# The second half of x asked for behind the second head of keys, in four transfers; a later block of constants, a later gate table, and two modulation products moved

## The chip, the cores and the metric

The kernel runs on the 8 cores of one Trainium2 chip. Each core executes the same program on its own 1024 tokens: cores 0 to 3 take four sequences of 256 tokens each of the prompt, cores 4 to 7 take one sequence of 1024 tokens each of the sample. Nothing is exchanged between the cores. The metric is the device time in microseconds (us) of the slowest core; lower is better. All weights are read from HBM by every core.

## The reference, cut to what matters

Two layers of a diffusion trunk, width 1024. Per layer:

```
sh1, sc1, ga1, sh2, sc2, ga2 = split(silu(c) @ w_ada[l] + b_ada[l], 6)      # the modulation, 6 x 1024
h    = rms_norm(x, g1) * (1 + sc1) + sh1
proj = h @ w_in                       # 11 groups of 256 columns
a, uv, p, r = split(proj)             # conv 512, gMLP 512, pooling 256, retention 6 x 256 (qf kf qb kb v g)
y    = concat(conformer_conv(a), chunk_gmlp(uv), multiscale_pool(p), retention(r))   # 4 x 256
x    = x + ga1 * (y @ w_out)
h    = rms_norm(x, g2) * (1 + sc2) + sh2
x    = x + ga2 * ((silu(h @ w_gate) * (h @ w_up)) @ w_ffn_out)               # inner width 2816
```

Retention rotates queries and keys (axial RoPE), forms chunk scores of 128 tokens under a decay mask, and carries a 64x64 state per head and direction. A last rms_norm follows the second layer. Outputs: the two activations and the final retention states of the prompt.

## The kernel before, in words

The activations lie transposed in SBUF, as 8 tiles of 128 features (kt 0 to 7) by two halves of 512 tokens. The tile `xT_sb` holds x in float32, `hT` the normalised and modulated input in bfloat16. Every projection is a unit of 8 matmuls of 128x128 by 128x512 that accumulate in one PSUM bank.

The order on every engine is written out by hand, one function per engine and stage (`pe_...`, `act_...`, `dve_...`, `pool_...`), and engines wait for each other on counted semaphores. A `Sig` is a semaphore whose marks are numbered; a `Ring` is a set of PSUM banks that are taken in turn.

Weights come in chunks of up to 1 MB (as bfloat16; HBM holds them as float32, and the transfer casts them). The order of the chunks is the list in `_chunk_order`: four chunks of `w_ada` (modulation), then `rk` (keys), `rq` (queries), `pool`, `vv` (values), three more of `w_ada` (chunks 4, 5, 6 of layer 0), `conv`, `dg` and so on. GpSimd's queue (POOL) issues them in that order in `pool_load`, each one as soon as its slot of SBUF is free; `rk` and `rq` are each issued as four transfers, one per head (`head_in[0][h]` for keys, `head_in[1][h]` for queries). Two blocks of bfloat16 constants (`spbf`) are issued between them: 256 columns with the identity and the rotation matrix after the fourth chunk, and 2560 columns (`conv_pw`, `wsT`, `pool_bd`; 640 KB) right behind the four heads of `rq`.

SyncE's queue (SP, function `sync`, L1546 and on) issues x and the float32 tables: 189 small columns, the rotary factors, the first half of x in two transfers of 1 MB, then, once the fourth chunk of `w_ada` has landed, the second half of x in two transfers of 1 MB, then, once the last head of queries has landed, the remaining 1280 columns of tables, then the retention state s0.

The first layer starts like this. TensorE computes four modulation products (`pe_mod`, L464, 32 small matmuls each), one per chunk of `w_ada`, and the sum of squares for the first half (`pe_stats`, L472). Then `pe_heads` works through 16 units, u = 0 to 15: u 0 to 3 are the four heads of keys and u 4 to 7 the four heads of queries, both on the first half of the tokens; u 8 to 15 repeat them on the second half. Each unit is a projection (L483), and the rotation of unit u-1 (L489, one matmul) follows the projection of unit u. VectorE multiplies each unit by the rotary factors (L1187, L1188), ScalarE copies it out (L879) once the rotation matmul of this unit is done.

Unit 8 is the first that needs `hT` of the second half. That is made while units 0 to 7 run: ScalarE squares the eight tiles of x (`act_sq`, L831), four behind unit 1 and four behind unit 2; VectorE adds the squares in pairs (`dve_pairs`, L1139); TensorE sums them over the features (`pe_stats`) behind unit STATS_AT[0] = 4; ScalarE forms the reciprocal root (`act_rs`, Ln at L840, Exp at L843); GpSimd (L1489) and VectorE (L1149) scale the tiles and ScalarE adds the shift and writes `hT` (`act_shift`, L851). The PE is fed tile by tile in unit 8 (`fine=True`).

Behind unit 14 stands the modulation product of chunk 4 of `w_ada`; `pe_pool_proj` (four units of the pooling branch) follows unit 15 and ends with the product of chunk 5; `pe_values` (L536, eight units) has the key transposes (L527) behind its units 0 to 3 and the product of chunk 6 behind unit 6. Each product is fetched from PSUM by VectorE in `dve_mod_fin` (L1107, L1109). In layer 1 the same three places hold chunks 7, 8 and 9. The values that these products give are used by the output projection and the feed-forward only.

## Time and profile before

| what | value |
|---|---|
| median of 3 runs | 832.84 us (831.11 to 834.34) |
| the profiled execution's own time | 832.41 us |
| span of its slowest core (core 5) | 830.4 us |
| spans of the eight cores | 825.0 to 830.4 us |
| PE busy, of core 5's span | 760.4 us (92%) |
| DVE, ACT, POOL busy | 391.1, 313.2, 130.6 us |
| HBM read | 190.84 MB, 236 GB/s over the span |

The span runs from the first to the last instruction of a core; the profiled time is 2.0 us more than the span of the slowest core. The slices of the page show the PE idle or nearly so in the first two (of 20.8 us each), then busy at nine tenths for almost all of the rest; the 16 DMA engines are fully busy from the start to about 120 us and rarely after that. What the change touches lies in the first 130 us, and in the same places of layer 1 for the modulation products.

### The profile page before, as it was taken

The numbers are of one execution on the slowest core, as the hardware profiler recorded it, in microseconds if no ns is written. First come the engines' busy times: TensorE is split into PE (matmuls) and PEld (weight loads), VectorE is DVE, ScalarE is ACT, GpSimd is POOL, SyncE is SP. The second block draws the span as 40 slices with busy tenths as digits, with TensorE's granted clock in tenths as the row PEclk, the third lists the DMA queues.
The fourth block names the chain that finished last, engine by engine and source line by source line (L and its number), as shares of the span: only waits on it lengthen the run. The fifth ranks groups of instructions, "written<-read, shape, count | busy, mean of one in ns | idle before, by whom it ended". The sixth has DMA issues, their size and how long they took to land.

```text
span 829.9 us, 13500 instructions; the slowest of 8 cores (825.0 to 830.4 us)
## 1 busy us (share of the span) xinstructions
PE 760.4 (92%) x4800; PEld 350.8 (42%) x4800; DVE 391.1 (47%) x637; ACT 313.2 (38%) x531; POOL 130.6 (16%) x162
## 2 busy tenths in 40 slices
PE   0278999899999999999999999889999999999994
PEld 0123445444444444444444454534344444444441
DVE  4336465677464646532237565666744111121144
ACT  3255454777711111131235336586921111111211
POOL 1214431201011010011124070300100000011110
PEclk9689999999999999999999999999999999999998
DMA  9999991787979999459998983380974434249993
GB/s 177 162 204 185 169 166 44 108 148 132 151 122 156 153 150 158 71 80 150 153 143 135 157 141 77 50 154 29 147 133 76 78 75 86 36 70 142 152 194 134
DMA packets 33310, 104.73 MB, mean 126 GB/s; under 512 B 2272, under 2 KB 3040, under 8 KB 32736
## 3 DMA queue, kind: packets, MB, share of 16 engines
q0 software_dynamic: 28928, 92.22, 69.9%
q1 hardware_dynamic: 4320, 11.67, 4.5%
q8 instruction: 41, 0.67, 0.3%
q14 instruction: 21, 0.17, 0.1%
HBM read 190.84 MB, written 5.24 MB: 236 GB/s over the span
## 4 chain that ended last, share of the span: by engine, by line
PE 78%; DMA 6%; DVE 6%; issue 4%; ACT 3%; POOL 2%; DVEq 0%; ACTq 0%; SPq 0%; POOLq 0%
PE ps L483 46%; PE ps L792 18%; PE ps L761 4%; DMA wring<-w_ada 4%; PE ps L536 3%; DMA xT_sb<-xT 2%; DVE ntmp L1149 1%; DVE xT_sb L1376 1%; PE ps L613 1%; PE ps L489 1%; PE ps L472 1%; PE ps L464 1%; DVE xT_sb L1155 1%; ACT sqb L831 1%; ACT L1058 1%
## 5 line engine op out<-in xcount | busy, mean ns | idle before, releaser
L483 PE MATMUL ps<-hT,wring 128*128 128x512 bf16 x1984 | 447.4, 383 | 10.7 <-DMA wring<-w_rq 3.5
L483 PEld LDWEIGHTS ps<-hT,wring 128*128 128x128 bf16 x1984 | 193.0, 98 | 250.2 <-issue 28.6
L792 PE MATMUL ps<-arena,wring 128*128 128x512 bf16 x704 | 152.6, 379 | 0.0
L1385 DVE TENSOR_TENSOR arena<-ps,arena 128x512 bf16<-128x512 f32 x88 | 60.8, 691 | 170.5 <-PE ps L483 166.2
L1058 ACT ACTIVATE arena<-ps 128x512 f32<-128x512 f32 x88 | 52.5, 597 | 225.7 <-PE ps L483 225.7
L1376 DVE SCALAR_TENSOR_TENSOR xT_sb<-ps,mod,xT_sb 128x512 f32<-128x512 f32 x64 | 48.0, 750 | 130.4 <-PE ps L792 109.9
L792 PEld LDWEIGHTS ps<-arena,wring 128*128 128x128 bf16 x704 | 68.9, 98 | 83.1
L831 ACT ACTIVATE sqb<-xT_sb 128x512 bf16<-128x512 f32 x80 | 46.6, 621 | 124.3 <-DVE xT_sb L1376 110.4
L761 PE MATMUL ps<-yTm,wring 128*128 128x512 bf16 x256 | 57.7, 379 | 1.8 <-ACT yTm L996 1.8
L1125 DVE CUSTOM_DVE_ANT_0 yTm<-yTm,arena,sp_sb 128x1024 bf16<-128x1024 bf16 x44 | 54.6, 1277 | 0.0
L1481 POOL DMA_DIRECT2D wring<-w_ffo x32 | 22.9, 714 | 190.0 <-PE ps L792 98.8
L1481 POOL DMA_DIRECT2D wring<-w_ffi x22 | 15.8, 717 | 206.1 <-PE ps L483 142.6
L851 ACT ACTIVATE hT<-ntmp,mod 128x512 bf16<-128x512 f32 x54 | 36.7, 713 | 28.0 <-DVE mod L1109 14.6
L1149 DVE SCALAR_TENSOR_TENSOR ntmp<-xT_sb,modA,rs_n 128x512 f32<-128x512 f32 x54 | 40.8, 796 | 7.2 <-ACT rs_n L843 5.7
L761 PEld LDWEIGHTS ps<-yTm,wring 128*128 128x128 bf16 x256 | 24.8, 98 | 32.3 <-issue 2.7
L464 PE MATMUL ps<-wring,silu_c 128*32 128x128 bf16 x192 | 5.4, 280 | 35.1 <-DMA wring<-w_ada 35.1
L1187 DVE TENSOR_TENSOR arena<-ps,arena 128x512 bf16<-128x512 f32 x32 | 22.0, 688 | 24.2 <-PE ps L483 24.2
L879 ACT ACTIVATE arena<-ps 128x512 bf16<-128x512 f32 x32 | 19.0, 593 | 33.5 <-PE ps L489 33.5
L536 PE MATMUL ps<-wring,hT 128*128 128x512 bf16 x128 | 29.6, 379 | 0.0
L1319 DVE TENSOR_TENSOR arena<-ps,dmaskT 128x512 bf16<-128x512 f32 x32 | 20.6, 685 | 14.2 <-PE ps L596 14.1
L1139 DVE TENSOR_TENSOR sqb<-sqb 128x512 bf16<-128x512 bf16 x40 | 16.1, 420 | 21.1 <-ACT sqb L831 21.1
L1481 POOL DMA_DIRECT2D yTm<-w_ada x15 | 10.8, 722 | 80.3 <-PE ps L483 80.3
(150 smaller groups left out, 572.1 us busy)
## 6 DMA issues: line engine op xcount, KB each, us to landing
wring<-w_ffi POOLq DMA_DIRECT2D x22, 1024.0 KB, 10.3
wring<-w_ffo POOLq DMA_DIRECT2D x32, 704.0 KB, 8.2
yTm<-w_ada POOLq DMA_DIRECT2D x15, 1024.0 KB, 11.9
wring<-w_ada POOLq DMA_DIRECT2D x6, 1024.0 KB, 21.7
wring<-w_dg POOLq DMA_DIRECT2D x4, 1088.0 KB, 20.4
xT_sb<-xT SPq DMA_DIRECT2D x4, 1024.0 KB, 14.6
wring<-w_wo POOLq DMA_DIRECT2D x4, 1024.0 KB, 17.4
yT<-xT_sb SPq DMA_DIRECT2D x16, 256.0 KB, 4.5
```

The lines of the kernel that those rows point to most:

```text
L483: ins = e.matmul(pst[:], lhsT=wv_kt(kt), rhs=hT[:, kt, HS[half]], start=(kt == 0), stop=(kt == 7))
L536: ins = e.matmul(pst[:], lhsT=hT[:, kt, c * 128:(c + 1) * 128], rhs=wv[:, kt, :], start=(kt == 0), stop=(kt == 7))
L761: ins = e.matmul(pst[:], lhsT=wv[ct // 4][:, kt, (ct % 4) * 128:(ct % 4 + 1) * 128], rhs=yT[:, kt, HS[half]], start=(kt == 0), stop=(kt == 7))
L792: ins = e.matmul(pst[:], lhsT=wv[:, j, :], rhs=act[:, j, HS[half]], start=(j == 0), stop=(j == 21))
L831: e.activation(out=sqb[:, kt, :], in_=xT[:, half, kt, :], func=AF.Square).then_inc(sq_done.mark(l, w, half, kt), 1)
L851: e.activation(out=hT[:, kt, HS[half]], in_=ntmp[:, kt % 4, :], func=AF.Identity, bias=mod_l[l][:, 24 * w + kt:24 * w + kt + 1], scale=mod ...
L1058: e.activation(out=sgt[:, n % 2, :], in_=big.of('G', l, j, half)[:], func=AF.Silu).then_inc(big.by_act.mark('G', l, j, half), 1)
L1125: ins = e.tensor_tensor_reduce(out=wv[:, q, :], in0=wv[:, q, :], in1=silu_row, scale=1.0, scalar=spc('b_fm', 48 * l + cc * 4 + q), op0=ALU ...
L1149: e.scalar_tensor_tensor(out=ntmp[:, kt % 4, :], in0=xT[:, half, kt, :], scalar=modA_l[l][:, 8 * w + kt:8 * w + kt + 1], in1=rs_n[:, half, ...
L1376: e.scalar_tensor_tensor(out=xT[:, half, ct, :], in0=pst[:], scalar=mod_l[l][:, gate + ct:gate + ct + 1], in1=xT[:, half, ct, :], op0=ALU. ...
L1385: e.tensor_tensor(out=act[:, j, HS[half]], in0=big.of('Up', l, j, half)[:], in1=sgt[:, n % 2, :], op=ALU.mult).then_inc(big.by_dve.mark('U ...
L1481: e.dma_start(out=homes[slot_of[i]][:, 0:n], in_=d_w[name[0]][_chunk_row(name)], max_dma_last_dim=8192).then_inc(slot_in[slot_of[i]].mark( ...
```

## The change

Six edits:

1. SP asks for the second half of x once the second head of keys has landed (`head_in[0][1]`), no longer once the fourth chunk of `w_ada` has. It comes in four transfers of two tiles (1024 columns, 512 KB) instead of two of four tiles (2048 columns, 1 MB). Each has its own semaphore.
2. ScalarE squares the tiles 0 and 1 behind unit 2, 2 and 3 behind unit 3, and 4 to 7 behind unit 4 (before: 0 to 3 behind unit 1, 4 to 7 behind unit 2). VectorE adds the first pair behind unit 3 and the other three behind unit 4 (before: two each behind units 2 and 3). The sum on TensorE and the root on ScalarE come behind unit 5 (`STATS_AT`, 5 instead of 4).
3. The 2560 columns of constants are issued behind the chunk `conv` instead of behind `rq`. TensorE waits for them at the first gate product instead of at the first key transpose.
4. The 512 columns of `gb_tab` are split off the tables and asked for once the second step of the retention state is done. VectorE waits for them at the first gate.
5. The modulation product of chunk 4 (7 in layer 1) stands at the end of the pooling projections instead of behind unit 14.
6. That of chunk 5 (8 in layer 1) stands behind the fourth unit of the values instead of at the end of the pooling projections. VectorE fetches it behind the four key products, ahead of the four query products.

The core of the diff:

```
-STATS_AT = (4, 1)
+STATS_AT = (5, 1)
@@ pe_heads
                 if u == STATS_AT[l]:
                     pe_stats(e, l, 0, 1)
-                if u == 14:
-                    pe_mod(e, l, 4 + 3 * l)
@@ pe_pool_proj
-            pe_mod(e, l, 5 + 3 * l)
+            pe_mod(e, l, 4 + 3 * l)
@@ pe_key_transpose
                 e.wait_ge(*qk_copied(l, 15))
-                e.wait_ge(sb_in.sem, sb_in.at())
@@ pe_values
                 if c < 4:
                     pe_key_transpose(e, l, c)
+                if c == 3:
+                    pe_mod(e, l, 5 + 3 * l)
@@ act_heads
-                if l == 0 and u in (1, 2):
-                    for kt in range(4 * u - 4, 4 * u):
+                if l == 0:
+                    for kt in {2: (0, 1), 3: (2, 3), 4: (4, 5, 6, 7)}.get(u, ()):
                         act_sq(e, 0, 0, 1, kt)
@@ dve_heads
-                if l == 0 and u in (2, 3):
-                    dve_pairs(e, 0, 0, 1, 4 * u - 8, 4 * u - 6)
+                if l == 0 and u in (3, 4):
+                    dve_pairs(e, 0, 0, 1, *((0,) if u == 3 else (2, 4, 6)))
@@ gpsimd
-                elif chunks[i] == ('rq', 0):
+                elif chunks[i] == ('conv', 0):
                     e.dma_start(out=sb[:, 0:rope_cols], in_=d_bf[:, 0:rope_cols]).then_inc(sb_in.mark(), 16)
@@ sync
-            e.wait_ge(*w_here(('ada', 0, FIRST_MODS[3])))
-            for k in range(2):
-                e.dma_start(out=xT[:, 1, 4 * k:4 * k + 4, :], in_=d_x[1, k].rearrange("p (kt t) -> p kt t", kt=4)).then_inc(x_in[1][k].mark(), 16)
+            e.wait_ge(head_in[0][1].sem, head_in[0][1].at(0))
+            for k in range(4):
+                e.dma_start(out=xT[:, 1, 2 * k:2 * k + 2, :], in_=d_x[1, k // 2].rearrange("p (kt t) -> p kt t", kt=4)[:, k % 2 * 2:k % 2 * 2 + 2]).then_inc(
+                    x_in[1][k].mark(), 16)
             e.wait_ge(head_in[1][3].sem, head_in[1][3].at(0))
-            e.dma_start(out=sp[:, small_cols:NS], in_=d_sp[:, small_cols:NS]).then_inc(tab_in.mark(), 16)
+            e.dma_start(out=sp[:, tab_cols:NS], in_=d_sp[:, tab_cols:NS]).then_inc(tab_in.mark(), 16)
@@
                 for i in (1, 3, 5, 7):
                     e.wait_ge(*step_done(l, i))
+                    if (l, i) == (0, 1):
+                        e.dma_start(out=sp[:, small_cols:tab_cols], in_=d_sp[:, small_cols:tab_cols]).then_inc(gb_in.mark(), 16)
```

How the instructions stand. On SP, near the start of the program, before:

```order
L1551 DMA xT_sb<-xT 128x2048 x2
L1554 DMA xT_sb<-xT 128x2048 [waits slot_in3]
L1554 DMA xT_sb<-xT 128x2048
L1556 DMA sp_sb<-sp 128x1280 [waits head_in1_3]
L1562 DMA arena<-s 128x256
```

and now (`slot_in3` is the fourth chunk of `w_ada`, `head_in0_1` the second head of keys, `head_in1_3` the last head of queries):

```order
L1556 DMA xT_sb<-xT 128x2048 x2
L1559 DMA xT_sb<-xT 128x1024 [waits head_in0_1]
L1559 DMA xT_sb<-xT 128x1024 x3
L1562 DMA sp_sb<-sp 128x768 [waits head_in1_3]
L1568 DMA arena<-s 128x256
```

Four transfers of half the columns stand where two stood, behind another wait; the tables behind them are shorter by 512 columns.

On ACT, from the copies of the first units to the root of the second half, before (L879 copies a unit out, L831 squares a tile of x, L840 and L843 form the root):

```order
L879 ACTIVATE arena<-ps 128x512 x2
L831 ACTIVATE sqb<-xT_sb 128x512 x4
L879 ACTIVATE arena<-ps 128x512
L831 ACTIVATE sqb<-xT_sb 128x512 x4
L879 ACTIVATE arena<-ps 128x512
L835 ACTIVATE tab_w<-ones_bf 128x1
L840 ACTIVATE rs_n<-ps 128x512
L843 ACTIVATE rs_n<-rs_n 128x512
```

and now (L882 copies, L834 squares, L843 and L846 form the root):

```order
L882 ACTIVATE arena<-ps 128x512 x3
L834 ACTIVATE sqb<-xT_sb 128x512 x2
L882 ACTIVATE arena<-ps 128x512
L834 ACTIVATE sqb<-xT_sb 128x512 x2
L882 ACTIVATE arena<-ps 128x512
L834 ACTIVATE sqb<-xT_sb 128x512 x4
L838 ACTIVATE tab_w<-ones_bf 128x1
L843 ACTIVATE rs_n<-ps 128x512
L846 ACTIVATE rs_n<-rs_n 128x512
```

The last four squares moved from behind the third copy to behind the fifth, directly ahead of the root.

## Rows read from the trace of the kernel before

**Rows 1.** The cores: span and mean granted clock.

```profile
core 1: 829.9 us, clock 0.977
...
core 5: 830.4 us, clock 0.977
```

**Rows 2.** PE on core 5: start, us, engine, line, op, count [idle before, releaser].

```profile
51.43 3.35 PE L483 MATMUL ps<-hT,wring 128*128 128x512 bf16 x8 [2.95 <-DMA wring<-w_rk]
...
55.65 1.89 PE L483 MATMUL ps<-hT,wring 128*128 128x512 bf16 x8 [0.66 <-DMA wring<-w_rq]
...
65.23 0.81 PE L483 MATMUL ps<-hT,wring 128*128 128x512 bf16 x3
...
69.86 0.38 PE L483 MATMUL ps<-hT,wring 128*128 128x512 bf16 x1 [0.24 <-ACT hT L851]
...
84.27 0.63 PE L464 MATMUL ps<-yTm,silu_c 128*32 128x128 bf16 x32 [2.16 <-DMA yTm<-w_ada]
84.83 3.33 PE L483 MATMUL ps<-hT,wring 128*128 128x512 bf16 x8
```

**Rows 3.** ACT on core 5, same columns: squares, root, last shift.

```profile
55.59 2.19 ACT L831 ACTIVATE sqb<-xT_sb 128x512 bf16<-128x512 f32 x4
...
59.61 0.63 ACT L843 ACTIVATE rs_n<-rs_n 128x512 f32<-128x512 f32 x1
...
69.01 0.71 ACT L851 ACTIVATE hT<-ntmp,mod 128x512 bf16<-128x512 f32 x1
```

**Rows 4.** SP's queue on core 5, same columns.

```profile
39.22 0.83 SPq L1554 DMA_DIRECT2D xT_sb<-xT  x2
61.32 0.33 SPq L1556 DMA_DIRECT2D sp_sb<-sp  x1
61.69 0.63 SPq L1562 DMA_DIRECT2D arena<-s  x1
```

**Rows 5.** Transfers issued at 39.2; at 39 to 40.2: KB, median us to landing.

```profile
xT_sb<-xT SPq DMA_DIRECT2D x1, 1024.0 KB, 11.6
...
xT_sb<-xT SPq DMA_DIRECT2D x2, 1024.0 KB, 13.8
```

**Rows 6.** Second key head, issued at 22.8.

```profile
wring<-w_rk POOLq DMA_DIRECT2D x1, 256.0 KB, 20.6
```

**Rows 7.** Tables and s0, issued at 61.32 and 61.69.

```profile
sp_sb<-sp SPq DMA_DIRECT2D x1, 640.0 KB, 12.0
...
arena<-s SPq DMA_DIRECT2D x1, 128.0 KB, 14.7
```

**Rows 8.** Packets of the whole execution, and of SP's queue (q1).

```profile
DMA packets 33310, 104.73 MB, mean 126 GB/s; under 512 B 2272, under 2 KB 3040, under 8 KB 32736
...
q1 hardware_dynamic: 4320, 11.67, 4.5%
```

**Rows 9.** Core 5 in stretches: PE, PEld, DVE, ACT, POOL busy, PEclk, DMA share, GB/s.

```profile
35.00:39.00 4.00, 0.00 (x0) 0.00 (x0) 2.76 (x5) 2.56 (x4) 0.42 (x1) 0.50 1.00 158
...
45.00:50.00 5.00, 3.49 (x17) 1.31 (x14) 3.59 (x6) 1.19 (x2) 0.00 (x0) 1.00 1.02 245
```

**Rows 10.** Core 1: ACT squares; PE's clock from 72 to 84 us.

```profile
57.47 2.19 ACT L831 ACTIVATE sqb<-xT_sb 128x512 bf16<-128x512 f32 x4 [2.78 <-DMA xT_sb<-xT]
...
72.00:84.00 12.00, 12.00 (x51) 5.13 (x50) 7.08 (x11) 4.79 (x11) 0.72 (x1) 0.89 1.04 173
```

**Rows 11.** Constants issued at 29.4; modulation chunk 7 issued at 89.45.

```profile
spbf_sb<-spbf POOLq DMA_DIRECT2D x1, 640.0 KB, 35.7
...
ntmp<-w_ada POOLq DMA_DIRECT2D x1, 1024.0 KB, 27.3
```

**Rows 12.** Core 5, PE at chunk 7's product; DVE at the state's first step.

```profile
121.11 0.63 PE L464 MATMUL ps<-ntmp,silu_c 128*32 128x128 bf16 x32
...
114.90 0.42 DVE L1227 TENSOR_TENSOR arena<-arena,ps 128x256 f32<-128x256 f32 x1 [2.13 <-PE ps L554]
```

**Rows 13.** Modulation chunk 4, issued at 41.7 to 42.1.

```profile
yTm<-w_ada POOLq DMA_DIRECT2D x1, 1024.0 KB, 42.3
```

More of the change, by code:

```diff
@@ L372, in _emit @@
         tab_in = Sig(prog, "tab_in", 16)
+        gb_in = Sig(prog, "gb_in", 16)
         sb_in = Sig(prog, "sb_in", 16)
         rope_in = Sig(prog, "rope_in", 16)
-        x_in = [[Sig(prog, "x_in%d_%d" % (half, kt), 16) for kt in range(2)] for half in range(2)]
+        x_in = [[Sig(prog, "x_in%d_%d" % (half, kt), 16) for kt in range(2 + 2 * half)] for half in range(2)]
         cs_in = Sig(prog, "cs_in", 16)
@@ L708, in pe_gate @@
         def pe_gate(e, l, ti, half):
+            if (l, ti, half) == (0, 0, 0):
+                e.wait_ge(sb_in.sem, sb_in.at())
             pst = duo.take(e, 'gate', l, ti, half)
@@ L818, in x_ready @@
             if l == 0 and w == 0:
-                e.wait_ge(x_in[half][kt // 4].sem, x_in[half][kt // 4].at())
+                part = kt // (2 if half else 4)
+                e.wait_ge(x_in[half][part].sem, x_in[half][part].at())
             elif w == 1:
@@ L1188, in dve_heads @@
                 e.tensor_tensor(out=pst[:], in0=pst[:], in1=cosT[:, HS[half]], op=ALU.mult).then_inc(qk_rot.mark(l, u), 1)
-                if l == 0 and u in (2, 3):
-                    dve_pairs(e, 0, 0, 1, 4 * u - 8, 4 * u - 6)
+                if l == 0 and u in (3, 4):
+                    dve_pairs(e, 0, 0, 1, *((0,) if u == 3 else (2, 4, 6)))
                 if u in SCALE_DVE[l]:
                     dve_scale(e, l, 0, 1, SCALE_DVE[l][u])
-                if u == 14:
-                    dve_mod_fin(e, l, 4 + 3 * l)
             if l == 0:
@@ L1198, in dve_keys_queries @@
         def dve_keys_queries(e, l):
-            dve_mod_fin(e, l, 5 + 3 * l)
+            dve_mod_fin(e, l, 4 + 3 * l)
             kdv = kdec[:].rearrange("p (d h) -> p d h", d=2)
@@ L1206, in dve_keys_queries @@
                     turn.by_dve.mark('tp', l, h), 1)
+            dve_mod_fin(e, l, 5 + 3 * l)
             for h in range(4):
@@ L1300, in dve_gate @@
             e.wait_ge(duo.full.sem, duo.full.at('gate', l, ti, half))
+            if (l, ti, half) == (0, 0, 0):
+                e.wait_ge(gb_in.sem, gb_in.at())
             e.tensor_tensor(out=s_gmlp[:, ti, HS[half]].rearrange("p (c i) -> p c i", c=4),
@@ L1547, in sync @@
             small_cols = SP32_OFF['gb_tab'][0]
+            tab_cols = SP32_OFF['diffT'][0]
             e.dma_start(out=sp[:, 0:small_cols], in_=d_sp[:, 0:small_cols]).then_inc(sp_in.mark(), 16)
```

## The prediction, made before the changed kernel was run

> **What bounds the kernel now.** I read the cores first. The spans lie between 825.0 and 830.4 us, and two cores stand out, core 5 with 830.4 and core 1 with 829.9, both with a lower granted clock [rows 1]. The time is that of the slowest core, so each step has to be followed on these two, and a gain on core 5 alone shows only down to core 1.
>
> Then PE's timeline over the first 130 us, because the slices of the page show the PE busy nearly all the time behind that, and the change does nothing there. On core 5 the PE waits 2.95 us for a head of keys, 0.66 us for a head of queries, then tile by tile in unit 8 (one matmul at a time, released by ACT's L851, from 65.23 to 69.86), and at last 2.16 us at 84.27 for chunk 4 of `w_ada`, after which the next unit takes 3.33 us instead of 1.89 [rows 2].
>
> The question is which of these waits ends last. The waits for heads do not: whatever they cost, the PE is ready for unit 8 at 65.2 and gets its last tile at 69.86 [rows 2]. So the end of unit 8 is set by a chain that begins with x: its second half is asked for at 39.22 [rows 4]; the first transfer lands 11.6 us later, at 50.8, and the median of the two is 13.8, so the second took 16.0 from its own issue at about 39.6 and landed at 55.6 [rows 5]. At 55.59 ACT starts the last four squares, at 60.24 (59.61 + 0.63) the root is done, at 69.72 (69.01 + 0.71) the last tile of `hT` is written [rows 3], and unit 8 ends at 70.2. From the last landing to the end of unit 8 it is 14.6 us of work on ACT, DVE, POOL and PE that nothing in the change shortens but the squares.
>
> **What the late request costs.** The second head of keys was issued at 22.8 and took 20.6 us, so it lands at 43.4 [rows 6]. SP therefore asks at 43.4 instead of 39.2, 4.2 us later. The traffic of x hardly touches this landing, since its effect on the moved bytes shows only later: 158 GB/s from 35 to 39 us without x, 245 GB/s from 45 to 50 us with it [rows 9].
>
> How long do four transfers take? The execution has 574 packets of 8 KB or more (33310 less 32736 [rows 8]). Four transfers of x with 128 rows of 8 KB are 512 of them, so each transfer of x now is 128 packets of 8 KB, 8 for each of 16 engines, and each of the new ones is 128 packets of 4 KB. What a transfer of 128 packets costs behind another on SP's queue, while POOL's queue is loaded, stands in two rows. The second transfer of x landed 4.8 us behind the first (50.8 to 55.6) [rows 5]. And s0, with packets of only 1 KB, landed at 76.4 (61.69 + 14.7), 3.1 us behind the tables at 73.3 (61.32 + 12.0) [rows 7]. An eighth of the bytes took two thirds of the time: what counts is mostly the number of packets, as if SP's queue got one packet's turn between packets of the other queue. A new transfer of 4 KB packets lies between, 3.1 to 4.8 us; I take 3.6, nearer the low end, because the packets of the heads that it meets first are half as long as the packets that s0 met. The first one carries a lag besides: 11.6 less 4.8 is 6.8 us. Sum: 6.8 + 4 x 3.6 = 21.2 us from the request to the last landing, against 16.4 now. The last piece lands at 43.4 + 21.2 = 64.6 instead of 55.6, 9.0 us later.
>
> The Trainium skill, DMA: Bandwidth & Descriptors, section "Queues, rings and completion order", says that each DMA engine goes round the queues that have work and changes only between packets. By that rule halving the packets halves what x gets in a turn, and the s0 row agrees with it (3.1 us for 8 packets per engine, however small); by bytes alone s0 would have taken an eighth of 4.8, or 0.6 us.
>
> One thing comes back: behind the last piece there are two squares and not four, half of 2.19, or 1.1 us [rows 3]. Net 9.0 - 1.1 = 7.9 us later for the root, for `hT` and for the end of unit 8. The bounds: if the whole 2 MB keeps its 16.4 us, the delay is 4.2 - 1.1 = 3.1 us; if each quarter takes what a half takes now, it is 11.6 + 3 x 4.8 = 26.0 us from the request, or 4.2 + 9.6 - 1.1 = 12.7 us.
>
> **The later squares and sums.** The last four squares now stand behind the copy of unit 4, whose rotation follows the projection of unit 5, which needs the second head of queries. That head is there by 61.3 at the latest, since SP's wait for the fourth head of queries ends then [rows 4], and earlier when x waits longer. So with x at 64.6 the landing decides and this order costs nothing; with x at 59.8 it may cost up to 1 us, as ACT could begin its four squares only a little before. While PE waits for the sum of squares it stands ahead of units 6 and 7, DVE stands in the pairs ahead of the rotation of unit 5, and ACT in the squares. Units 6 and 7 are some 4 us of work (8 matmuls from 55.65 took 1.89) that then fall between the sum and the first tiles of unit 8. The chain from root to last tile is 9.5 us long (60.24 to 69.72), which covers them, even at the 3.35 us of the unit at 51.43 [rows 2, 3]. Cost 0; if the cover failed, 1 to 3 us.
>
> **The removed waits.** The heads of keys and queries come sooner, which removes 2.95 and 0.66 us of PE idle on core 5. They are covered by the chain above, so they bring 0. The wait at 84.27 goes: chunk 4 lands at 84.0 (41.7 + 42.3) [rows 13] and is now needed only behind the pooling projections. That brings 2.16 us and the slow unit behind it, 3.33 - 1.89 = 1.44: 3.6 us [rows 2]. It is a gain of core 5. Core 1 has no wait there; its loss is a granted clock of 0.89 from 72 to 84 us, right behind the thin stretch of unit 8 [rows 10], and that stays, because the stretch stays. The next to be late would be chunk 5, in the values; it has four units more than before, some 8 us.
>
> **Constants and tables.** The 640 KB of constants landed at 65.1 (29.4 + 35.7) [rows 11]; moved behind `conv` they let pooling, values and chunk 4 in earlier, none of which is waited for any longer. Chunk 7, behind the constants as before, landed at 116.8 (89.45 + 27.3) and is used at 121.11 [rows 11, 12], so it has 4.3 us, and the whole program to there moves later with x. Cost 0. If that cover went, 1 to 2 us. The gate table is needed only in the gated branch, behind the attention. Two modulation products keep their cost and only move. VectorE fetches one 0.5 us earlier than the query products end; it has 2.13 us of idle at the state's first step [rows 12]. Cost 0, in both layers.
>
> **The sum.** Core 1 got its last x at 57.4 (squares start at 57.47 behind a wait for it [rows 10]), by the same chain; it shifts by 7.9 and gains nothing: 829.9 + 7.9 = 837.8. Core 5: 830.4 + 7.9 - 3.6 = 834.7. Slowest core 837.8, or 7.4 us more than 830.4. Against the profiled execution's own 832.41 that is 839.8. The median of the runs is 0.4 us above the profiled one, so on it the prediction is 832.84 + 7.4 = 840.2 us.
>
> **The rivals.**
> 1. x keeps its share. The 16.4 us hold, as bytes and not packets decide. For it: 245 GB/s while x flows shows the engines at more bytes, not fewer. Against it: s0. Delay 3.1, core 1 at 833.0, plus 2.6: 835.4 us.
> 2. The x chain isn't later. The lag of 6.8 us was made by a queue that is shorter at 43.4, and small pieces pipeline. Then core 1 stays about where it is, core 5 drops below it: 832.84 - 0.5 = 832.3, and 830 to 834 with a clock that dips less or more. Against it: the tables, asked for at 61.3 with less traffic queued, still took 12.0 us for 5 KB packets [rows 7].
> 3. The waits of the PE are the bound after all, and all come back: 2.95 + 0.66 + 3.6 = 7.2 us, 825.6. This needs unit 8 to be ready sooner although x is asked for later. The rows speak against it.
> 4. Worse than forecast: each quarter takes 4.8 us, and the PE, idle ahead of the sum and thin in unit 8, returns at half clock. Core 1 at 842.6, plus up to 1.9 for a slow unit as at 84.83. From 844 to 847 us. It decides from a landing later than about 67.5.
>
> **How the numbers follow.** Forecast 0.50 (837.5 to 843); rival 1 0.26; rival 2 0.11; rival 3 0.05; rival 4 0.08. I call faster and slower what differs by over 0.5%, 4.2 us, about what a measurement of this kernel can tell: below 828.7 and above 837.0. Slower: forecast, rival 4 and a small part of rival 1, 0.60. Faster: rival 3 and a bit of rival 2, 0.06. The same: 0.34. The range for 8 in 10 takes in rival 1 and most of rival 2's upper edge: 832.5 to 844. The forecast's own range is 837.5 to 843.
>
> **What would show it.** In the changed profile: SP's four transfers issued at about 43.4, the last landing at 64 to 65 us (at 59.8 rival 1; by 57 rival 2); a PE wait ahead of the sum of squares behind unit 5 in place of the waits for heads; the root done near 68 instead of 60.2; unit 8 ending near 78; no wait at the product of chunk 4; and no slow unit behind it on core 5. The prediction is wrong if the last piece lands before 61 us, or if the end of unit 8 doesn't carry through to the end of the span.

## The result, and the profile after

The changed kernel takes 843.25 us (median of 5 runs, 842.03 the lowest) against 832.66 for the kernel before on the same chip: a ratio of 1.0124, 95% interval 1.0102 to 1.0146. By that ratio it is slower by some 10.3 us, where 7.4 had been forecast. Runs above 850 us, in which the cores of one die or of both fell behind the others at a lower granted clock (873.20 and 886.78 us here), are left out of every ratio and of the times given for the experiments, so 843.25 is the highest of the three runs that count and 842.63 their median.

Every time inside a run comes from one profiled execution of that kernel, as a mean of eight cores or of the core that is named. Two executions of one kernel (edits 3 to 6 alone, below) have their roots 0.9 us apart, so differences of that size are not read.

The cores of the profiled execution (842.63 us), in place of [rows 1]; all eight lie within 3.9 us now, and the slowest is core 6:

```profile
core 1: 840.4 us, clock 0.982
...
core 5: 839.4 us, clock 0.970
core 6: 840.8 us, clock 0.969
```

ACT's timeline of core 5 in the changed kernel (start, us, engine, line, operation, count [idle before, releaser]), in place of [rows 3]. The line of the squares is L834 now, that of the root L846, that of the shift L854:

```profile
53.92 1.15 ACT L834 ACTIVATE sqb<-xT_sb 128x512 bf16<-128x512 f32 x2 [2.04 <-DMA xT_sb<-xT]
...
56.52 1.15 ACT L834 ACTIVATE sqb<-xT_sb 128x512 bf16<-128x512 f32 x2 [0.97 <-DMA xT_sb<-xT]
...
62.61 1.15 ACT L834 ACTIVATE sqb<-xT_sb 128x512 bf16<-128x512 f32 x2 [4.45 <-DMA xT_sb<-xT]
69.28 1.15 ACT L834 ACTIVATE sqb<-xT_sb 128x512 bf16<-128x512 f32 x2 [5.53 <-DMA xT_sb<-xT]
...
72.48 0.63 ACT L846 ACTIVATE rs_n<-rs_n 128x512 f32<-128x512 f32 x1
```

Each pair of squares is released by a piece of x, so these starts are the landings: 53.9, 56.5, 62.6 and 69.3 us. The gaps are 2.6, 6.1 and 6.7 us, where the prediction had 3.6 three times. The root ends at 73.1 (72.48 + 0.63), 12.9 us later than in [rows 3].

PE's timeline of the same core, same columns, in place of [rows 2]:

```profile
53.42 1.89 PE L484 MATMUL ps<-hT,wring 128*128 128x512 bf16 x8 [0.30 <-DMA wring<-w_rq]
...
64.43 0.58 PE L473 MATMUL ps<-sqb,ones_bf 128*128 128x512 bf16 x1 [5.65 <-DVE sqb L1142]
71.11 0.59 PE L473 MATMUL ps<-sqb,ones_bf 128*128 128x512 bf16 x1 [6.09 <-DVE sqb L1142]
71.49 3.62 PE L484 MATMUL ps<-hT,wring 128*128 128x512 bf16 x8
...
82.06 0.38 PE L484 MATMUL ps<-hT,wring 128*128 128x512 bf16 x1 [0.24 <-ACT hT L854]
82.28 0.47 PE L490 MATMUL ps<-arena,spbf_sb 128*128 128x512 bf16 x1
82.54 3.53 PE L484 MATMUL ps<-hT,wring 128*128 128x512 bf16 x8
...
104.99 0.63 PE L465 MATMUL ps<-yTm,silu_c 128*32 128x128 bf16 x32
105.55 1.90 PE L534 MATMUL ps<-wring,hT 128*128 128x512 bf16 x8
```

Three things are to be seen. The waits for heads of 2.95 and 0.66 us have shrunk to 0.30, and in their place the sum of squares (L473) waits 5.65 and 6.09 us behind unit 5. Chunk 4's product (L465) waits for nothing at 104.99. And two units of 8 matmuls are slow: unit 6, the first behind the waits for the sum of squares, takes 3.62 us, and the unit behind unit 8 takes 3.53 us instead of 1.89. Such a unit behind unit 8 stands on seven of the eight cores now (2.92 to 3.57 us, all but core 0); before it stood on cores 1, 3 and 4 (2.91 to 3.47 us). The stretches of core 5 (us, busy time and count of PE, PEld, DVE, ACT and POOL, PEclk, DMA share, GB/s), and the last one of core 1, show the clock around it:

```profile
60.00:68.00 8.00, 0.58 (x1) 0.10 (x1) 0.43 (x1) 1.15 (x2) 0.00 (x0) 0.50 0.96 169
72.00:84.00 12.00, 9.66 (x31) 3.54 (x30) 8.98 (x10) 8.36 (x13) 7.77 (x6) 0.78 1.03 167
...
84.00:96.00 12.00, 12.00 (x52) 5.22 (x51) 7.57 (x12) 5.29 (x13) 1.28 (x2) 0.91 0.76 129
```

While the PE waits it stands at 0.50, the 1.2 GHz level, and from 72 to 84 us the mean is 0.78, on core 1 as well. This is not to be compared with the 0.89 of [rows 10]: the work that stood at 72 to 84 us then stands 12 us later now, and there core 1 has 0.91. SP's queue, the transfers (KB, us from issue to landing) and the packets, in place of [rows 4], [rows 5] and [rows 8]:

```profile
43.42 2.91 SPq L1559 DMA_DIRECT2D xT_sb<-xT  x4
...
xT_sb<-xT SPq DMA_DIRECT2D x1, 512.0 KB, 10.4
...
DMA packets 33742, 104.73 MB, mean 125 GB/s; under 512 B 2320, under 2 KB 3088, under 8 KB 33424
...
q1 hardware_dynamic: 4752, 11.67, 4.6%
```

Packets of 8 KB or more fell from 574 to 318 (33742 less 33424): the 256 of the second half are 512 smaller ones now. SP takes 2.91 us to issue four transfers; the two of [rows 4] took 0.83.

Where the time appears, as means over the eight cores of the two profiled executions:

| us | before | after | later by |
|---|---|---|---|
| SP's request for x's second half | 39.0 | 43.3 | 4.3 |
| last squares start | 55.6 | 68.8 | 13.2 |
| root done | 60.5 | 72.6 | 12.1 |
| end of unit 8 | 70.6 | 82.0 | 11.5 |
| first product of the values | 94.0 | 104.9 | 10.8 |
| end of the span | 827.4 | 839.2 | 11.8 |

The whole loss exists when the last piece of x lands; from there it is carried to the end. (The first product of the values has one modulation product of 0.6 us less ahead of it than before.)

### The profile page after: what moved, and what is told of

It reads as the page before. It is cut to its first block, busy times and chain, and to the rows that moved or that the text cites. A ratio compares the mean times of both kernels' runs of the same rounds, so it can differ in the third digit from the quotient of the medians.

```text
span 840.8 us, 13423 instructions; the slowest of 8 cores (836.9 to 840.8 us)
## 1 busy us (share of the span) xinstructions
PE 755.8 (90%) x4720; PEld 350.9 (42%) x4800; DVE 392.0 (47%) x637; ACT 313.6 (37%) x531; POOL 130.8 (16%) x162
## 2 busy tenths in 40 slices
DMA packets 33742, 104.73 MB, mean 125 GB/s; under 512 B 2320, under 2 KB 3088, under 8 KB 33424
## 4 chain that ended last, share of the span: by engine, by line
PE 75%; DMA 7%; DVE 5%; issue 5%; ACT 4%; POOL 2%; SPq 0%; DVEq 0%; ACTq 0%; POOLq 0%
PE ps L484 45%; PE ps L794 18%; PE ps L763 4%; PE ps L534 3%; DMA xT_sb<-xT 3%; DMA wring<-w_rk 2%; DMA wring<-w_ada 2%; DVE xT_sb L1380 1%; DVE ntmp L1152 1%; PE ps L613 1%; PE ps L490 1%; PE ps L473 1%; DVE xT_sb L1158 1%; ACT L1061 1%; POOL ntmp L1493 1%
## 5 line engine op out<-in xcount | busy, mean ns | idle before, releaser
L484 PE MATMUL ps<-hT,wring 128*128 128x512 bf16 x1936 | 445.1, 384 | 12.1 <-ACT hT L854 3.6
L834 ACT ACTIVATE sqb<-xT_sb 128x512 bf16<-128x512 f32 x80 | 46.8, 621 | 133.1 <-DVE xT_sb L1380 110.4
L1485 POOL DMA_DIRECT2D wring<-w_ffo x32 | 22.8, 714 | 190.0 <-PE ps L794 98.8
L854 ACT ACTIVATE hT<-ntmp,mod 128x512 bf16<-128x512 f32 x54 | 36.7, 712 | 25.8 <-DVE mod L1112 13.8
L763 PEld LDWEIGHTS ps<-yTm,wring 128*128 128x128 bf16 x256 | 24.8, 98 | 32.2 <-issue 2.6
L465 PE MATMUL ps<-wring,silu_c 128*32 128x128 bf16 x192 | 5.1, 268 | 34.5 <-DMA wring<-w_ada 34.5
L1190 DVE TENSOR_TENSOR arena<-ps,arena 128x512 bf16<-128x512 f32 x32 | 22.0, 689 | 23.5 <-PE ps L484 22.8
L882 ACT ACTIVATE arena<-ps 128x512 bf16<-128x512 f32 x32 | 19.0, 594 | 33.1 <-PE ps L490 33.0
L1142 DVE TENSOR_TENSOR sqb<-sqb 128x512 bf16<-128x512 bf16 x40 | 16.1, 420 | 30.2 <-ACT sqb L834 30.2
L1323 DVE TENSOR_TENSOR arena<-ps,dmaskT 128x512 bf16<-128x512 f32 x32 | 20.6, 685 | 14.5 <-PE ps L596 14.4
L473 PE MATMUL ps<-sqb,ones_bf 128*128 128x512 bf16 x40 | 12.5, 412 | 12.3 <-DVE sqb L1142 12.3
## 6 DMA issues: line engine op xcount, KB each, us to landing
wring<-w_ffi POOLq DMA_DIRECT2D x22, 1024.0 KB, 10.8
wring<-w_wo POOLq DMA_DIRECT2D x4, 1024.0 KB, 18.5
```

The source lines that it names most:

```text
L484: ins = e.matmul(pst[:], lhsT=wv_kt(kt), rhs=hT[:, kt, HS[half]], start=(kt == 0), stop=(kt == 7))
L763: ins = e.matmul(pst[:], lhsT=wv[ct // 4][:, kt, (ct % 4) * 128:(ct % 4 + 1) * 128], rhs=yT[:, kt, HS[half]], start=(kt == 0), stop=(kt == 7))
L834: e.activation(out=sqb[:, kt, :], in_=xT[:, half, kt, :], func=AF.Square).then_inc(sq_done.mark(l, w, half, kt), 1)
L854: e.activation(out=hT[:, kt, HS[half]], in_=ntmp[:, kt % 4, :], func=AF.Identity, bias=mod_l[l][:, 24 * w + kt:24 * w + kt + 1], scale=mod ...
L1485: e.dma_start(out=homes[slot_of[i]][:, 0:n], in_=d_w[name[0]][_chunk_row(name)], max_dma_last_dim=8192).then_inc(slot_in[slot_of[i]].mark( ...
```

## The experiments

Theory A: the loss is the time from request to last landing, and the number of packets makes it. Rival B: x moves by bytes, and the late request or the late squares make the loss. Rival C: constants, tables or the moved modulations take part. "Edit 1" is the late request in four transfers, "edit 2" the later squares and sums, "edits 3 to 6" the constants, the gate table and the two modulations. All ratios are to the kernel before on the same chip.

**Two transfers instead of four.** The changed kernel, but x's second half in two transfers, as before:

```
-            for k in range(4):
-                e.dma_start(out=xT[:, 1, 2 * k:2 * k + 2, :], ...
+            for k in range(2):
+                e.dma_start(out=xT[:, 1, 4 * k:4 * k + 4, :], ...
```

> The changed kernel with one thing undone: x's second half comes in two transfers of four tiles (8 KB packets) again, still asked for behind the second head of keys; squares, pairs and sum stay as changed. Theory (SP's queue gets a packet's turn between packets of POOL's queue, so halved packets double the time per byte): from the request to the last landing it is 16.4 to 18.5 us again instead of 25.8, the last piece lands at 60 to 62 us, and the median is 835 to 838 us. Rival A (the late request is what costs, the cut into four does not): landing stays at about 69 us and the time at 842 to 844. Rival B (only the cut costs): the time is that of before, 832 to 834, although the request is 4.2 us later.

Measured: 833.0 to 834.6 us, ratio 1.0035 (1.0019 to 1.0050). From request to last squares it is 16.1 us in the mean of the cores (15.7 to 16.5), as before the change, and the root is at 62.9. The last piece lands at 58.1 on core 5, sooner than the 60 to 62 that was expected, and the time is below the 835 to 838. ACT on core 5:

```profile
58.12 2.19 ACT L834 ACTIVATE sqb<-xT_sb 128x512 bf16<-128x512 f32 x4 [1.01 <-DMA xT_sb<-xT]
```

So about 7.4 us of the loss (1.0124 less 1.0035) go when the cut into four is undone, and 2.9 us stay.

**Early request, four transfers.** The changed kernel with the old condition on SP:

```
-            e.wait_ge(head_in[0][1].sem, head_in[0][1].at(0))
+            e.wait_ge(*w_here(('ada', 0, FIRST_MODS[3])))
```

> The changed kernel with one thing undone: x's second half is asked for when the fourth chunk of w_ada has landed (39.2 us), still in four transfers of 4 KB packets. Theory: request to last landing shorter than the 25.8 us of the changed kernel, 21 to 24 us, because more of the pieces meet the short packets of the heads (gaps of 2.5 to 4.5 us seen for the second and third piece, 6.6 for the last one that met long packets); last landing at 60 to 63 us, median 835 to 838. Rival A (the late request alone costs): landing at 55.6, 830 to 833 us. Rival B (only the cut costs, whatever it meets): 25.8 us, landing at 65, 838 to 840.

Measured: ratio 1.0041 (1.0021 to 1.0061). Where the squares waited for x (cores 0, 1, 3, 4, 5), it took 22.1 us from the request (21.2 to 22.8), against 25.5 (24.8 to 26.6) in the changed kernel. The same four transfers take longer when they are asked for later; the root comes at 64.0 instead of 72.6. So 6.9 us of the loss (1.0124 less 1.0041) go when the late request alone is undone. The two shares are not a sum: the loss of 10.3 us needs the cut and the late request together.

**Two transfers, packets cut to 4 KB.** This splits packets from requests: two requests, but the 512 packets of the changed kernel.

```
(from the experiment with two transfers; the output is cut in the same way)
-   in_=d_x[1, k].rearrange("p (kt t) -> p kt t", kt=4))
+   in_=d_x[1, k].rearrange("p (a t) -> p a t", a=2), max_dma_last_dim=4096)
```

> The changed kernel with x's second half in two transfers of 1 MB, whose rows are cut into packets of 4 KB; two requests on SP instead of four, the same packets as with four transfers. Theory (packets decide): last landing as in the changed kernel, 25 to 26 us behind the request; each transfer counts 256 packets; since the first two tiles can only be squared when four have landed the time is 842 to 844.5 us. Rival (the number of transfers decides, by their own latency or by the 3.3 us that SP spends on issuing four): landing as with two transfers of 8 KB packets, 16 to 18.5 us behind the request, 835 to 838 us.

Measured: 839.1 us in a single run, too little for a ratio. The trace counts the packets, and ACT on core 5 shows the landing:

```profile
q1 hardware_dynamic: 4720, 11.67, 4.4%
...
65.86 2.19 ACT L834 ACTIVATE sqb<-xT_sb 128x512 bf16<-128x512 f32 x4 [4.91 <-DMA xT_sb<-xT]
```

That is 256 packets more on SP's queue than with 8 KB packets (4464), and 21.7 us from the request (20.5 to 23.2) against 16.1. The bytes, the moment (41.9 us in both) and the number of requests are alike; only the packets differ. Rival B's bytes fall here. The result lies between both expectations, 25 to 26 us and 16 to 18.5: packets explain over half of what the changed kernel added, not all.

Why they count can be seen in the packets themselves (packets and MB of each queue on core 5; q1 is SP's, q0 POOL's). With x in 8 KB packets, two transfers, from 49 to 54 us:

```profile
q1 hardware_dynamic: 148, 1.08, 67.1%
q0 software_dynamic: 148, 0.27, 36.5%
```

In the changed kernel, with 4 KB packets, from 49 to 54 us, then from 57 to 62 us:

```profile
q1 hardware_dynamic: 205, 0.77, 51.6%
q0 software_dynamic: 206, 0.38, 47.9%
...
q0 software_dynamic: 137, 0.48, 58.9%
q1 hardware_dynamic: 137, 0.50, 41.2%
```

In these stretches each packet of x goes with one packet of the other queue, whatever their sizes. (Towards the end of x the other queue gets more, 123 to 81 from 62 to 67 us; why is not shown.) A smaller packet of x shortens its own part of such a pair and not the other's: at 148 pairs in 5 us the 256 packets of 8 KB need 8.6 us, at 205 pairs in 5 us the 512 packets of 4 KB need 12.5 (estimates from these rows). And the price depends on the other queue. Its packets have a mean of 1.8 KB up to 54 us (0.38 MB in 206) and of 3.5 KB from 57 us on (0.48 MB in 137), and the pairs fall from 205 to 137 in 5 us. Whatever pushes pieces of x behind 56 us makes them slower still.

**Four transfers with 8 KB packets.** The other half of the split: each transfer takes half of the partitions.

```
+            for k in range(2):
+                for r in (slice(0, 64), slice(64, 128)):
+                    e.dma_start(out=xT[r, 1, 4 * k:4 * k + 4, :], in_=d_x[1, k][r, :]...
```

> The changed kernel with four requests for x's second half, but each is one half of the partitions of four tiles, so that the rows and packets are 8 KB again: four requests, 256 packets in all instead of 512. Squares of four tiles wait for two requests. Theory (packets decide): from the request to the last square's start 16 to 18.5 us, as with two requests of 8 KB rows (16.2 us measured, 22.3 us with two requests of 4 KB packets, 25.5 us with four); time 833 to 835. Rival (what lies between 22.3 and 25.5 us is the cost of four requests as such, 3 us of SP's time): 19 to 20 us, and 835 to 838.

Measured: 836.17 us, ratio 1.0064 (1.0047 to 1.0081); 19.0 us from the request (18.0 to 19.9), root at 65.9. ACT on core 5:

```profile
62.34 2.19 ACT L834 ACTIVATE sqb<-xT_sb 128x512 bf16<-128x512 f32 x4 [2.82 <-DMA xT_sb<-xT]
```

This is what the rival expected, not the theory. Two more requests cost 2.9 us at equal packets, and this term was in none of the sums of the prediction. SP issues for 3.3 us here (2.9 to 3.8) instead of 1.1, so part of it may be the later issue of the last transfer. The transfers also cover 64 partitions each instead of 128; no run separates that from their number.

**One transfer with 16 KB packets.** The kernel before with edits 3 to 6, x's second half as one transfer, its layout in memory changed so that a partition's row is 16 KB:

```
-    d_x = dram_in("xT", [2, 2, 128, 2048])
+    d_x = dram_in("xT", [2, 128, 4096])
...
+            e.dma_start(out=xT[:, 1, :, :], in_=d_x[1].rearrange("p (kt t) -> p kt t", kt=8))
```

> Edits 3 to 6, and x's second half in one transfer of 2 MB with rows of 16 KB per partition, asked for at the fourth chunk as before: 128 rows instead of 256. Theory (packets decide): if a packet can be 16 KB, q1 has 128 packets fewer and the landing comes 11 to 14 us behind the request instead of 16.2; all eight squares can be made without a wait for x, the root moves by -1 to +1 us, the time is 828 to 831. Rival (bytes decide, or packets are cut to 8 KB): landing 15 to 16.5 us behind the request, all eight squares behind it, root 1 to 2 us later, 830 to 833.

Measured: ratio 1.0019 (1.0009 to 1.0028). The first squares, which wait for all 2 MB, start 14.5 us behind the request (13.9 to 15.0), above the 11 to 14 that were expected, and SP's queue has 4320 packets instead of 4464: the 128 fewer of x and 16 of the request saved. It doesn't pay; the root is at 61.3, against 59.0 and 59.9 in the two executions with edits 3 to 6 alone. The first four squares now wait for the whole 2 MB, and the last four stand behind the copy of unit 2, which waits for the PE, which waits longer for its heads (3.8 us at the longest such wait in the mean of the cores, against 2.2 and 2.5).

Together, for the same 2 MB beside the same weights (microseconds from the request to the start of the squares that wait for the last piece; the early request is at 38.5, the late ones are at 41.9 to 42.1 us, and at 43.3 in the changed kernel):

| requests | packets of x's half | us from request | root | ratio |
|---|---|---|---|---|
| 1 (early) | 128 of 16 KB | 14.5 | 61.3 | 1.0019 |
| 2 (late) | 256 of 8 KB | 16.1 | 62.9 | 1.0035 |
| 4 (late) | 256 of 8 KB | 19.0 | 65.9 | 1.0064 |
| 2 (late) | 512 of 4 KB | 21.7 | 68.4 | none |
| 4 (late) | 512 of 4 KB | 25.5 | 72.6 | 1.0124 |

Packets: 21.7 - 16.1 = 5.6 us with two requests, 25.5 - 19.0 = 6.5 with four. Requests: 19.0 - 16.1 = 2.9 and 25.5 - 21.7 = 3.8 us; in the last figure the request is also 1.4 us later, which by the experiment with the early request (3.4 us less for a request 4.9 us sooner) may be 1 us of it, an estimate. The two add up nearly, and the end of the run follows the root.

**Edit 1 undone.** The changed kernel with the early request in two transfers, so that edit 2 stands with edits 3 to 6:

```
-            e.wait_ge(head_in[0][1].sem, head_in[0][1].at(0))
+            e.wait_ge(*w_here(('ada', 0, FIRST_MODS[3])))
+            (two transfers, as in the first experiment)
```

> The changed kernel with edit 1 undone altogether (two transfers, asked for at the fourth chunk of w_ada), the later squares, pairs and sum (edit 2) kept. Against the kernel with edits 3 to 6 alone (fast runs 828.8 and 830.9, root of the second half at 57.6 to 60.4 us) it shows what edit 2 costs. Prediction's step: x is there at 54 to 56 us but the last squares stand behind the rotation of unit 4, which follows unit 5's projection, so the root comes 1 to 3 us later, 60 to 63 us, and the time is 830 to 832. Rival (the order of the squares is free): root and time as with edits 3 to 6 alone.

Measured: 834.92 us, ratio 1.0058 (1.0038 to 1.0077). ACT on core 5:

```profile
56.09 1.14 ACT L834 ACTIVATE sqb<-xT_sb 128x512 bf16<-128x512 f32 x2
...
58.03 2.18 ACT L834 ACTIVATE sqb<-xT_sb 128x512 bf16<-128x512 f32 x4
```

No square waits for x here: they stand behind the copies of units 2, 3 and 4, and the root comes at 63.5 instead of 59 to 60, and the time is above the 830 to 832 that were expected. Edit 2 costs 4 us at the root where x is early. With the late request its price disappears, since x is late anyway: two transfers late (1.0035) are no worse than two transfers early (1.0058). It is also a reason why undoing the request or the cut alone stops at 1.0035 and 1.0041: edit 2 holds the root near 63.

**Edits 3 to 6 alone**, run twice. From the kernel before:

```
-                if u == 14:
-                    pe_mod(e, l, 4 + 3 * l)
...
-                elif chunks[i] == ('rq', 0):
+                elif chunks[i] == ('conv', 0):
...
+                    if (l, i) == (0, 1):
+                        e.dma_start(out=sp[:, small_cols:tab_cols], ...
```

> The kernel before with edits 3 to 6 alone (constants behind conv, gate table behind the second state step, the two modulation products moved); request, transfers, squares and sum of x as before. Theory (the chain from x sets the end of unit 8, the wait for chunk 4 hits core 5 most): core 5 gains up to 3.6 us, the others 0 to 1; core 1 with its own clock dip stays, so the median moves by 0 to -3 us, 830 to 833. Rival (some of the 10.6 us that the change costs comes from these edits, as VectorE fetches a modulation ahead of the query products or the constants delay later chunks): 834 us or more.

Measured: 828.8 and 830.93 us in two runs, too few for an interval; the root is at 57.6 to 60.4 on the eight cores.

> The kernel with edits 3 to 6 alone once more, for an interval. Theory: the wait at chunk 4's product and the slow unit behind it are gone, worth up to 3.6 us on the slowest core: 828 to 830 us, ratio 0.997 to 0.999. Rival (they are free, as the two edits 3 and 4 alone gave 0.9998): ratio 1.000.

Measured: ratio 0.9993 (0.9984 to 1.0002), no gain that can be told from none.

**The constants and the gate table alone, the modulations alone.** The same diff in two parts: the lines on `chunks` and `sp` in the first kernel, those on `pe_mod` (with `dve_mod_fin`) in the second:

> The kernel before with edits 3 and 4 alone: the 640 KB of constants behind conv, the gate table behind the second state step; modulation products in their old places. Theory: chunk 4 of w_ada lands 4 to 6 us earlier (at 78 to 80 instead of 84.0), so that the wait of 2.16 us on core 5 and of 0.4 to 0.8 us on others at its product is gone without moving the product; the gain of 2 to 2.5 us of edits 3 to 6 is had by these two, 829 to 830.5 us. Rival (only moving the product helps): time as before, 831 to 832.

Measured: ratio 0.9998 (0.9989 to 1.0008).

> The kernel before with edits 5 and 6 alone, the two modulation products behind pooling and in the values. Theory: the wait for chunk 4 (2.16 us on core 5) is gone here too, since the product comes 10 us later: ratio 0.997 to 0.999. Rival: 1.000, or over it, since VectorE fetches a modulation ahead of the query products.

Measured: ratio 0.9998 (0.9989 to 1.0008). In both, the products of chunks 4 and 5 wait for no DMA on any core, so either half of the change takes core 5's wait away, and neither moves the time, as the rivals of both expectations had it. Rival C falls.

**Asking sooner.** Edits 3 to 6, x's second half asked for at the third chunk of `w_ada`:

```
-            e.wait_ge(*w_here(('ada', 0, FIRST_MODS[3])))
+            e.wait_ge(*w_here(('ada', 0, FIRST_MODS[2])))
```

> Edits 3 to 6 alone, and x's second half asked for one chunk of w_ada EARLIER than in the kernel before (at the third, about 33 us), two transfers of 8 KB rows. Theory (the chain from x sets the end of unit 8): the last squares start at 49 to 51 us, but units 1 to 7 wait longer for their heads, whose last one lands at about the same 58 to 61 us; the end of unit 8 moves from about 69.2 to 66 to 68 us, and the time from 829 to 827 or 828 us. Rival (x then takes engine time from the fourth chunk of w_ada and from the keys, so unit 0 starts 2 to 5 us later and units 4 to 7 end behind the chain): no gain, or 830 to 834 us.

Measured: 833.86 us, ratio 1.0038 (1.0025 to 1.0052), a loss, as the rival had it. x lands at about 46 us, but its squares stand behind the copies of units 1 and 2 and start when those are done; the first key head meanwhile comes later, and unit 0 with it. PE and ACT on core 5:

```profile
46.84 5.14 PE L484 MATMUL ps<-hT,wring 128*128 128x512 bf16 x16 [6.47 <-DMA wring<-w_rk]
```

```profile
57.59 2.18 ACT L834 ACTIVATE sqb<-xT_sb 128x512 bf16<-128x512 f32 x4
```

The root is at 62.9, as late as with the late request in two transfers.

**Asking sooner, and moving what follows.** The same, with all eight squares ahead of the copy of unit 0, the pairs behind unit 0, and the sum, scales and shifts moved up:

```
-STATS_AT = (4, 1)
-SCALE_DVE = ({5: 1, 6: 4, 7: 7}, ...
+STATS_AT = (1, 1)
+SCALE_DVE = ({3: 1, 4: 4, 5: 7}, ...
...
+            if l == 0:
+                for kt in range(8):
+                    act_sq(e, 0, 0, 1, kt)
```

> Edits 3 to 6, x's second half asked for at the third chunk of w_ada (two transfers of 8 KB rows), and the chain behind it pulled forward to fit: all eight squares ahead of the copy of unit 0, the pairs behind unit 0, sum and root behind unit 1, scales and shifts at units 3 to 5. Theory (x at 47 us was held back only by the squares that stand behind the copies of units 1 and 2): root at 53 to 55 us, hT of the second half complete before unit 7 ends, no tile by tile waits in unit 8, which ends at 64 to 66 us instead of 69; the time is 825 to 828 us, below both kernels. Rival (the heads, which land no sooner than before, now bound: unit 0 starts at 47 instead of 41 and units 1 to 7 run back to back): unit 8 ends at 68 to 70 and the time is 829 to 832.

Measured: ratio 0.9958 (0.9943 to 0.9974), runs of 825.37 to 829.34 us. It beats both kernels. ACT and PE on core 5:

```profile
48.49 2.19 ACT L834 ACTIVATE sqb<-xT_sb 128x512 bf16<-128x512 f32 x4 [1.68 <-DMA xT_sb<-xT]
...
54.50 0.63 ACT L846 ACTIVATE rs_n<-rs_n 128x512 f32<-128x512 f32 x1
```

```profile
46.89 5.44 PE L484 MATMUL ps<-hT,wring 128*128 128x512 bf16 x16 [5.63 <-DMA wring<-w_rk]
...
63.75 0.38 PE L490 MATMUL ps<-arena,spbf_sb 128*128 128x512 bf16 x1 [0.48 <-DVE ps L1191]
...
66.02 1.89 PE L484 MATMUL ps<-hT,wring 128*128 128x512 bf16 x8
```

The wait for the first head is as long as in the experiment before (5.9 us in the mean of the cores against 5.8), yet the run is faster: the root is at 55.3, unit 8 (at 66.02) has no wait tile by tile any more, and the values start at 89.6 instead of 90.9 and 92.2 (the two executions with edits 3 to 6 alone). What sets the end of unit 8 is x, until x is early enough; then it is the PE with its heads. The squares and sums moved up without the earlier request were not run.

## Why the prediction came out as it did

The direction and the chain were right, and the size was not: 840.2 us were forecast, 843.25 measured. That lies within the range of 832.5 to 844, 0.25 us beyond the upper edge of the likeliest case's own range (837.5 to 843), and the median of the three runs that count, 842.63, lies just inside it. Point by point:

- **The request** was put 4.2 us later. Measured 4.3. Right.
- **The first piece** was put at 6.8 + 3.6 = 10.4 us. Measured 10.4 on core 5, 9.2 to 12.3 us on the eight cores. Right for the core that it was worked out for.
- **The later pieces** were put at 3.6 us each, 21.2 us to the last landing. Measured 2.6, 6.1 and 6.7 on core 5 (3.2, 5.2 and 6.2 in the mean) and 25.5 us in all: 4.3 us more. This is the step that failed, by its size. Two things stood missing. The first is what else is in the queues. The forecast let every piece meet the short packets of the heads. The packet rows show POOL's packets at 1.8 KB up to 54 us; the second piece, landed by 56.5, took 2.6 us. They are at 3.5 KB from 57 us on, where the third and fourth piece took 6.1 and 6.7. Of POOL's later chunks `w_pool` lands at 65.6 and `w_vv` at 74.5 us there. The request 4.9 us sooner took 3.4 us less (22.1), which agrees. The second is the number of requests, which the sum had at nothing: SP needs 2.91 us to issue four, and two more requests cost 2.9 to 3.8 us. With two requests for the same 512 packets the run took 21.7 us, close to the 21.2 of the sum, though with pieces of other lengths. How the 4.3 us divide between the two isn't settled, since a late piece also meets longer packets.
- **Packets, not bytes.** Right, and now measured: 21.7 against 16.1 us at equal requests. The Trainium skill, DMA: Bandwidth & Descriptors, section "Queues, rings and completion order", has each engine take turns between queues packet by packet. The trace agrees with it, if the profile's packets are taken for that rule's: 205 packets of x to 206 of the other queue, 148 to 148, 137 to 137. Halving them does not double the 16.4 us, as a turn of the other queue is paid twice and the bytes of x only once: 12.5 us instead of 8.6 by the estimate above.
- **The order of the squares** was put at 0, up to 1 us for x at 59.8. In the changed kernel it is indeed 0, because each pair of squares waits for its piece, and it is 0 as well with x at 58.1 (two transfers, late), where the last four squares wait for x. With x earlier than that, which the forecast did not price, the order alone costs 4 us at the root: ACT's copies of units 2 to 4 come only when the PE has the heads of the units behind them, so squares behind these copies inherit the waits for heads.
- **One piece back, 1.1 us** for two squares fewer behind the last landing. Right: the last squares are 13.2 us later, the root 12.1.
- **Cover of units 6 and 7.** Right, though unit 6 ran at half clock (3.62 us instead of 1.89): the PE has both done at 77.4 us on core 5 and then waits tile by tile, as before.
- **Core 5's 3.6 us** (wait and slow unit). The wait went, and the unit behind the product of chunk 4 is not slow (1.90 us at 105.55). But a slow unit of 3.53 us came at 82.54, behind unit 8, where core 5 had none before. From the end of unit 8 to the first product of the values core 5 takes 23.1 us instead of 26.0. That the gain would show only down to core 1 was right: edits 3 to 6, which hold it, moved the time by nothing that can be measured.
- **Core 1's clock** was to stay at its dip behind unit 8. Right: it moved along with unit 8, with a unit of 2.92 us at 84.04 (2.91 at 72.55 before) and 0.91 from 84 to 96 us (0.89 from 72 to 84 before).
- **The end.** Core 1's root came 12.15 us later and its span grew by 10.5 only. The forecast had no term for this. With its own chain carried through in full, a root 12.1 us later would have given some 845 us, so the time is nearer the forecast than its landing was, and that is luck.

The rivals: the first (bytes) fell with the cut packets; its 835.4 us is right with 2.4 us between core 1's span and the median, not with the 2.6 that it names. The second (x not later) fell with the trace, and the third (waits of the PE) too, since all but 0.30 us of those waits were gone in the run that loses 10 us. The fourth put the last landing beyond 67.5 us, with each quarter at 4.8 us and the PE coming back at half clock; the landing was at 69.3 and the PE did come back so. It describes the run better than the forecast does, at the upper bound of the landing (26.0 us against 25.5), though by a wrong split: on core 5 no piece behind the first took 4.8. Its time, 844 to 847 us, came out too high: on core 1 the slow unit behind unit 8 was there before (2.91 us) and was no charge on top, the slow unit 6 lay under the chain from the root, and the span grew less than the root. With two requests added at their measured 2.9 to 3.8 us, the forecast's 21.2 would have been 24.1 to 25.0.

What stays open: why the span grows by 11.8 us in the mean of the cores and the slowest core's by 10.4 only (the slowest core changes from execution to execution, and two profiles can't tell that from chance); why the clock falls behind unit 8 on some cores and not on others; and what in a further request costs the time.

## What to carry to other kernels

When a transfer shares the DMA engines with a loaded queue, count its packets and its requests, not its bytes: cutting 2 MB from two requests into four smaller ones with half the packet size made it 9.4 us longer here, and nothing that piece-by-piece consumption could win came near that (1.1 us). Look at the size of the other queue's packets at the moment when the transfer will run: in the middle of x, each of its packets went with one of them. Find the chain that ends last, and ignore waits that lie beside it: the removed waits of the PE were worth nothing, while the fastest run waits 5.9 us for its first head. An earlier request paid here only with the instructions that consume the data moved up; alone it lost 0.4%, together they won 0.4%.

## What the runs showed of the hardware

- In three stretches of 5 us in which SP's and POOL's queues both had work, their packets went one for one: 148 to 148, 205 to 206 and 137 to 137, with packets of x of 8 or 4 KB beside packets of 1.8 or 3.5 KB.
- For 2 MB on SP's queue beside a loaded POOL queue, 256 more packets cost 5.6 to 6.5 us, two more requests 2.9 to 3.8 us.
- SP spends 0.8 to 1.2 us on issuing two such transfers at 37 to 40 us (0.9 to 1.8 at 41 to 43), 1.8 to 2.4 us on four at 38 to 39 us, and 2.5 to 3.8 us on four at 41 to 45 us. Issuing is not a fixed price; what it depends on was not tested.
- A row of 16 KB moves as one packet (128 fewer packets for 2 MB). Going from 8 to 16 KB and from two requests to one saved 1.6 us (16.1 to 14.5), while going from 8 to 4 KB cost 5.6.
